# Placing the front of the second unit's recurrence inside the first unit's projection

## The edit

A new step, `wst`, at the start of an even layer sends the chunk weights, which `sgu_in` did before. `gw` of the second unit, which loads its gate weights, moves from behind the first unit's projections to the end of the first unit's recurrence. In the first unit's recurrence the fillers (modulation groups in layer 0, w2 groups in layer 2) move from u to n, ahead of the second gates. The second unit's recurrence becomes a generator, `other`, of which four parts (x, c, g, n) go into `oproj` of block 0 and one (c) behind `oproj` of block 1; its input tile is loaded ahead of the SGU mix. Fewer w1 groups go with the remaining parts, and two parts of a LayerNorm go with each of them instead of one: 52 of the 64 groups are placed by the end of the second unit's projection, where it was 59, so that 12 follow it instead of 5 (13 and 6 with the one behind its last group).

```diff
--- before.py
+++ after.py
@@ -246,16 +246,16 @@
 
 
 
-    def lru(l, u, txa, tga):
+    def lru(l, u, tiles):
 
 
         bs = BLOCKS[u]
 
         def xa(c4):
             for b in bs:
-                o.step("xa", l, c4, b, txa, o.bank("xa.copy", l, c4, b))
+                o.step("xa", l, c4, b, tiles[0], o.bank("xa.copy", l, c4, b))
             if c4 == 3:
-                o.release(txa, "xa", l, 3, bs[-1])
+                o.release(tiles[0], "xa", l, 3, bs[-1])
 
         def conv(c4):
             if u == 0:
@@ -306,9 +306,9 @@
             yield "c", p
             if p:
                 for b in bs:
-                    o.step("ga", l, p - 1, b, tga, o.bank("ya", l, p - 1, b))
+                    o.step("ga", l, p - 1, b, tiles[1], o.bank("ya", l, p - 1, b))
                 if p == 4:
-                    o.release(tga, "ga", l, 3, bs[-1])
+                    o.release(tiles[1], "ga", l, 3, bs[-1])
             yield "i", p
             if p < 3:
                 o.step("xcb", l, u, p + 1)
@@ -345,20 +345,19 @@
 
 
         j = l // 2
+        o.step("wst", l)
         if l:
             o.step("gw", l, 0)
         else:
             o.step("xb", tiles[0])
-        tu = tv = None
-        gv = None
-        for at, p in lru(l, 0, *tiles):
+        tu = tv = gv = None
+        for at, p in lru(l, 0, tiles):
             if at in ("n", "q"):
                 flush_z()
                 sums(2)
-            if l and ((at, p) in (("c", -1), ("i", 0)) or (at == "u" and p < 4)):
+            if l and ((at, p) in (("c", -1), ("u", 0)) or (at == "n" and p < 4)):
                 next(filler, None)
-            if not l and at == "u" and p < 4:
-                next(filler, None)
+            if not l and at in ("n", "u") and p < 4:
                 next(filler, None)
             if (at, p) == ("n", 4):
                 o.step("sgrow1", l, o.bank("sgrow.rs", l))
@@ -377,6 +376,7 @@
                 if l:
                     norm_later(2 * l - 1, 2)
                 o.step("sgu_in", l)
+                o.step("gw", l, 1)
                 tu = o.load("w_in_ab", j, 2)
                 wo0 = o.load("w_out_ab", j, 0)
             if p == 4 and at in ("n", "c"):
@@ -391,22 +391,43 @@
         if not l:
             for kc in range(KC):
                 o.step("h0", kc, 1)
-        w1t[0] = o.load("ffn_w1", l, 0)
+        tiles = [o.load("w_in_ab", j, 0), None]
         trickle(len(xq), 0)
         for _ in sgu_mix(l, 0, tu):
             drive(background, 2)
-        w1t[1] = o.load("ffn_w1", l, 1)
+        w1t[0] = o.load("ffn_w1", l, 0)
         o.step("g2b2", 0, l, 3, 2 * l)
-        txa = tga = None
-        for b in BLOCKS[0]:
-            for dc in oproj(l, b):
-                if b == 1 and dc == 3:
-                    o.release(wo0, "op", l, 1, 3)
-                    txa = o.load("w_in_ab", j, 0)
-                if b == 1 and dc == 7:
-                    o.release(wo1, "op", l, 1, 7)
-                    tga = o.load("w_in_ab", j, 1)
-        o.step("gw", l, 1)
+        while background:
+            drive(background)
+        other = lru(l, 1, tiles)
+        gv = got = None
+
+        def mixer_part():
+
+            nonlocal gv, got
+            at, p = next(other)
+            if at == "u":
+                trickle(2, 1)
+            if at == "n" and p > 1:
+                if got:
+                    ada_use(*got)
+                if p < 4:
+                    got = ada_load(l + 1)
+                else:
+                    gv = sgu_v(l, 1, o.load("w_in_ab", j, 3))
+            return at, p
+
+        for dc in oproj(l, 0):
+            if dc in (0, 2, 5, 7):
+                mixer_part()
+        for dc in oproj(l, 1):
+            if dc == 3:
+                o.release(wo0, "op", l, 1, 3)
+                w1t[1] = o.load("ffn_w1", l, 1)
+            if dc == 7:
+                o.release(wo1, "op", l, 1, 7)
+                tiles[1] = o.load("w_in_ab", j, 1)
+        mixer_part()
 
         def w1_stream():
             queue = [(0, 0), (1, 0), (0, 1), (1, 1)] + [(fq, b) for fq in range(2, 8) for b in BLOCKS[0]]
@@ -431,27 +452,21 @@
         def more(n):
             for _ in range(n):
                 next(w, None)
-                drive(background, 1)
-
-        gv = got = None
-        for at, p in lru(l, 1, txa, tga):
-            more({"x": 2, "c": 2, "g": 1, "n": 2, "i": 1, "q": 1, "u": 1}[at] if p < 4 else 1)
-            if at == "u":
-                trickle(2, 1)
-            if at == "n" and p > 1:
-                if got:
-                    ada_use(*got)
-                if p < 4:
-                    got = ada_load(l + 1)
-                else:
-                    tv = o.load("w_in_ab", j, 3)
-                    gv = sgu_v(l, 1, tv)
+                drive(background, 2)
+
+        more(4)
+        for i in range(4):
+            at, p = mixer_part()
+            more(1)
+        while (at, p) != ("u", 4):
+            at, p = mixer_part()
+            more(2 if at == "n" else 1)
         trickle(len(xq), 1)
         tu = o.load("w_in_ab", j, 2)
         for _ in gv:
             more(1)
         wo0 = o.load("w_out_ab", j, 0)
-        for _ in sgu_mix(l, 1, tu):
+        for i, _ in enumerate(sgu_mix(l, 1, tu)):
             more(1)
         wo1 = o.load("w_out_ab", j, 1)
         wout[l] = [wo0, wo1]
@@ -1501,7 +1516,7 @@
                 if l:
                     q.wait_ge(*hid_read(l - 1, u))
                 q.run(e.dma_start(out=areas[u].gwt.rearrange("p g c n -> p (g c n)"), in_=lru_w[l // 2])).then_inc(*q.mark("in_gates%d" % u, "gw", l, u, by=16))
-            elif k == "sgu_in":
+            elif k == "wst":
                 l, = a
                 if l:
                     q.wait_ge("mx", l - 2, 3, 2)
```

## The program it belongs to

```python
for l in range(DEPTH):
    sh1, sc1, g1, sh2, sc2, g2 = ada_mod(cond, w_ada[l], b_ada[l])
    h = x * (1 + sc1) + sh1
    if l % 2 == 0:
        xa, ga, ub, vb = jnp.split(h @ w_in_ab[j], 4, axis=-1)
        # conv of width 4, gates r and i (64x64 per head), u, scan, both directions
        ya, h_f, h_b = lru_mixer(xa, ga, j, ...)
        yb = sgu_mixer(ub, vb, sgu_ln_g[j], sgu_ln_b[j], sgu_ws[j], sgu_bs[j])
        mix = jnp.concatenate([ya, yb], axis=-1) @ w_out_ab[j]
    else:
        mix = fourier_mixer(h) @ w_out_c[j]
    x = layer_norm(DEEPNORM_ALPHA * x + g1 * mix, ln_g[l, 0], ln_b[l, 0])
    h = x * (1 + sc2) + sh2
    f = jnp.square(jax.nn.relu(h @ ffn_w1[l])) @ ffn_w2[l]
    x = layer_norm(DEEPNORM_ALPHA * x + g2 * f, ln_g[l, 1], ln_b[l, 1])
```

## Baseline

| | |
|---|---|
| time, median of 3 runs | 2213.11 us (2208.14 to 2213.72) |
| the profiled execution's own time | 2216.98 us |
| its span on the slowest core (core 0) | 2215.4 us |
| spans of the 8 cores | 2184.8 to 2215.4 us |
| TensorE busy | 1999.9 us, 90% |
| VectorE, ScalarE, GpSimd busy | 51%, 38%, 9% |
| mean granted TensorE clock, core 0 | 0.941 |

### One profiled run, no edit

How to read it: one execution, slowest core, us unless ns; L and a number is a source line. 1 busy time by engine, 2 the same in 40 slices (tenths; PEclk the granted TensorE clock), 3 DMA queues, 4 the chain that set the end, 5 groups by cost and what they waited for, 6 DMA issues and landing times.

```text
span 2215.4 us, 26710 instructions; the slowest of 8 cores (2184.8 to 2215.4 us)
## 1 busy us (share of the span) xinstructions
PE 1999.9 (90%) x11280; PEld 964.7 (44%) x11280; DVE 1121.0 (51%) x1725; ACT 841.6 (38%) x1304; POOL 201.5 (9%) x257
## 2 busy tenths in 40 slices
PE   1679799899999999999887879989999898999997
PEld 0234344344454544444433434434444454444446
DVE  0686675541237465322687667555123556542226
ACT  1673673320025453310376457433001445332014
POOL 0002001100000310000011110010000022000000
PEclk9879889899998999999998998999999898999998
DMA  9782367375653047693543325936547302332212
GB/s 196 136 143 46 60 112 135 59 131 87 105 152 81 1 80 111 105 146 55 86 76 56 61 48 95 152 59 126 93 86 190 76 6 38 58 58 50 46 29 106
DMA packets 31887, 195.88 MB, mean 88 GB/s; under 512 B 3580, under 2 KB 6164, under 8 KB 11032
## 3 DMA queue, kind: packets, MB, share of 16 engines
q0 software_dynamic: 23040, 163.85, 43.9%
q1 hardware_dynamic: 8728, 30.33, 4.0%
HBM read 351.64 MB, written 6.34 MB: 162 GB/s over the span
## 4 chain that ended last, share of the span: by engine, by line
PE 75%; DVE 12%; DMA 5%; ACT 5%; issue 2%; SPq 0%; POOL 0%; another core or an unknown queue 0%; ACTq 0%; DVEq 0%
PE pb L885 74%; DVE XS L1219 5%; DMA XS<-xin 2%; ACT BIG L1062 2%; DVE BIG L1227 2%; DMA RING<-w_ada 2%; DVE XS L1227 1%; DVE BIG L1350 1%; PE pb L1026 1%; ACT HB L1062 1%; DVE BIG L1219 1%; ACT BIG L1065 1%; DVE BIG L1224 1%; DMA BIG<-lru_w 1%; ACT L1062 1%
## 5 line engine op out<-in xcount | busy, mean ns | idle before, releaser
L885 PE MATMUL pb<-HB,RING 128*128 128x512 bf16 x3648 | 870.2, 398 | 65.3 <-ACT HB L1062 39.7
L885 PE MATMUL pb<-BIG,RING 128*128 128x512 bf16 (+1 forms) x3968 | 864.2, 375 | 11.4 <-ACT BIG L1065 7.8
L885 PEld LDWEIGHTS pb<-HB,RING 128*128 128x128 bf16 x3648 | 366.3, 101 | 538.1 <-issue 120.0
L885 PEld LDWEIGHTS pb<-BIG,RING 128*128 128x128 bf16 x3968 | 383.6, 99 | 433.3 <-issue 11.0
L1227 DVE SCALAR_TENSOR_TENSOR BIG<-pb,BIG 128x512 bf16<-128x512 f32 x384 | 264.0, 691 | 345.5 <-ACT BIG L1062 344.9
L1227 DVE SCALAR_TENSOR_TENSOR XS<-pb,MOD,XS 128x512 f32<-128x512 f32 (+1 forms) x196 | 144.2, 739 | 543.9 <-PE pb L885 543.7
L1062 ACT ACTIVATE BIG<-pb 128x512 bf16<-128x512 f32 (+1 forms) x432 | 254.8, 596 | 422.0 <-PE pb L885 405.1
L1062 ACT ACTIVATE HB<-XS 128x512 bf16<-128x512 f32 (+1 forms) x196 | 121.8, 622 | 697.7 <-DVE XS L1227 684.9
L1219 DVE TENSOR_TENSOR XS<-XS,pb 128x1024 f32<-128x1024 f32 (+1 forms) x200 | 231.7, 1173 | 12.8 <-PE pb L1026 10.0
L1062 ACT ACTIVATE HB<-XS,B2T,G2T 128x512 bf16<-128x512 f32 x168 | 127.1, 804 | 67.8 <-DVE XS L1219 67.8
L885 PE MATMUL pb<-BIG 128*128 128x512 bf16 (+4 forms) x472 | 113.7, 373 | 35.4 <-ACT BIG L1062 16.6
(11 more groups left out here) (77 smaller groups left out, 888.4 us busy)
## 6 DMA issues: line engine op xcount, KB each, us to landing
RING<-ffn_w POOLq DMA_DIRECT2D x82, 1024.0 KB, 9.7
RING<-w_ada POOLq DMA_DIRECT2D x48, 1024.0 KB, 13.3
RING<-w_in_ab POOLq DMA_DIRECT2D x16, 1024.0 KB, 10.2
RING<-w_out_ab POOLq DMA_DIRECT2D x8, 1024.0 KB, 10.9
BIG<-pd SPq DMA_DIRECT2D x4, 2048.0 KB, 17.5
BIG<-w_out_c SPq DMA_DIRECT2D x4, 2048.0 KB, 8.4
XS<-xin SPq DMA_DIRECT2D x8, 512.0 KB, 46.4
yout<-XS SPq DMA_DIRECT2D x8, 512.0 KB, 2.8
```

The lines of the kernel that those rows point to most:

```text
L885: return q.run(e.matmul(out, lhsT=lhsT, rhs=rhs, start=start, stop=stop, **kw))
```

## Timing with the edit

Change in run time: -1.5%.

The kernel now takes 2176.24 us (median of 4 runs, 2171.26 to 2177.92), against 2211.24 us before (4 runs, 2208.14 to 2213.72). The ratio is 0.9845, with a 95% interval of 0.982 to 0.9869: 35 us faster. Executions in which the cores of a die ran some per cent longer at a clearly lower granted clock are left out of the ratios and of the times compared here.

A forecast was written before the change was run, and what follows sets the result against it. TensorE was taken to bound the kernel where the change acts, its idle time being the gain. Terms 5 + 4 + 3 + 12 + 4 - 6 = 22 us gave 2191 us, between 2176 and 2208.

The forecast's parts named there:

- moved loads and a moved front shorten the wait behind block 1's projection: Behind block 1's projection, earlier loads and the recurrence's front inside block 0's projection save 4 us (third layer) and 3 us (first).
- the w2 groups moved in the first recurrence are worth nothing: Ahead of the second gates, w2 groups fill TensorE's idle time in a stage set by ScalarE and VectorE; nothing counted.
- The hole behind block 2's projection closes in both even layers: Behind block 2's projection, seven more kept w1 groups fill TensorE's 6.4 us idle time in both even layers: 12 us gained.
- the clock gives back 4 us: In the hole behind block 2's projection the granted clock was 0.56; closing holes spares such stretches: 4 us gained.
- The chunk weights sent at the third layer's start: In the third layer, sending them early removes a 7.87 us TensorE wait; 5 us counted, as the recurrence's engines may lag.
- contention of the front with block 0's evictions: In block 0's projection, the recurrence's front competes with the evictions: 3 us lost.
- modulation tiles left bare: Modulation tiles have fewer groups in front of them: 3 us lost.
- The named way to a slower kernel: Loads issued in order no longer hide: two modulation-tile transfers per even layer bare for some 8 us each, about 2220 us.

## Afterwards

### Why the prediction was right, and where its sum was short

The prediction was faster, 2191 us, by a sum of 22 us; it came out at 2176.24 us, 35 us faster than before. The direction and the main place were right; the size was short by more than a third, and the time lies at the very edge of the range (from 2176). Two of its steps failed: that moved loads and a moved front shorten the wait behind block 1's projection, and that the w2 groups moved in the first recurrence are worth nothing.

The main cause is the seven w1 groups per even layer that are kept for behind the second unit's projection (a group is 8 matmuls that depend on nothing nearby). Before, TensorE idled there for 6.6 and 6.9 us (median of the cores) until the last block was normalised. With the groups given back to the recurrence, and everything else of the change left in, the stretches from the first unit's SGU to the first w2 matmul took 579.5 us over both layers, against 557.2 us with the change and 579.8 us before it: 22.3 us, nearly two thirds of the gain. Put alone into the kernel before, the same seven groups saved 16.1 us in these stretches; the other 6 us need the rest of the change beside them.

Point by point:

- The hole behind block 2's projection closes in both even layers, 12 us, and the clock gives back 4 us: right in kind and too small, 16 us said, 22.3 us measured. The idle time was sized well (6.4 us twice, 13.5 us in sum of the medians). The clock was not: seven groups more are 12.1 us of work, but TensorE's busy time in this stretch rose only from 72.1 to 79.7 us, as the granted clock went from 0.93 to 1.00. So 4.5 us per layer, 9 us in all, came from matmuls that no longer ran at the lower level, beside the 13.5 us of idle time. This term of the clock was the one mis-sized: 4 us said, 9 us measured. The Trainium skill, in "TensorE: Matmul & The Clock Gate" (What's actually happening), says that the clock has two levels and is set by how busy TensorE was of late; the trace agrees, with a mean of 0.66 in the hole itself, 0.93 in the 57.6 us behind it and 1.00 where the hole is gone.
- Behind block 1's projection, 7 us over both layers, as the loads go out early and the front of the second unit's recurrence runs in block 0's projection: this step failed. The DMA waits (2.83 us in the first layer, 3.96 and 2.96 us in the third) did go, but other waits took their place: on core 0 in the first layer 1.56 + 2.79 + 1.75 us for evictions and for block 0's norm, and 5.46 us for a cast that queues behind block 1's norm on ScalarE, 11.6 us where 12.2 us stood before. With fronts and loads moved and the groups not kept, nothing was gained (579.5 against 579.8 us). What they are worth shows only together with the kept groups: the kernel before that only keeps the groups took 563.7 us in these stretches, 6.5 us more than the changed one. A recurrence with fewer groups between its steps has less to hide its waits behind: with the groups kept and nothing else changed, TensorE's idle time from the first unit's SGU to the end of block 2's projection grew by 11.3 us over both layers, and in the changed kernel, where a part of the recurrence is already done, by only 2.4 us.
- The chunk weights sent at the third layer's start, 5 us for a wait of 7.87 us: too careful. Sent late again, they cost 9.2 us (median of the cores) in the stretch where they are awaited, with 8.32 us of bare wait on core 0. Nothing else held the SGU's start up for long.
- The w2 groups moved ahead of the second gates count nothing, as ScalarE and VectorE set that stage: this step failed. With them back in their old places the third layer's first recurrence took 85.7 us, against 81.2 us. Of these 4.5 us only 1.2 us are idle time of TensorE; 3.3 us are its busy time, 72.2 against 68.9 us for the same matmuls, at a granted clock of 0.90 against 0.94. If the two other engines set the whole stage, faster matmuls would have saved nothing. Which of the matmuls lie on its path, no run separates.
- Against it 6 us, 3 for contention of the front with block 0's evictions and 3 for modulation tiles left bare: the second did not come. Between the first unit's SGU and the end of block 2's projection TensorE waited for a modulation tile for at most 1.5 us at a time, where it had been up to 2.8 us. The contention by itself no run shows. What did stand against the gain are waits for a w1 tile of up to 3.5 us (up to 2.0 us before), and perhaps 1 to 2 us in layer 0 ahead of the SGU.

In sum, against the one profile of the kernel before: 22.6 us between the first unit's SGU and the first w2 matmul, over both layers, and 12.5 us in the third layer's first recurrence (93.7 to 81.2 us) make the 35 us. The named way to a slower kernel, two transfers left bare for 8 us each in every even layer, did not come.

What stays open: how the 6.5 us divide between the front, the early loads and the LayerNorm parts that now go two at a time, for no run moved one of them alone without baring other waits.

Open too is how much of the 35 us is the change. Four variants gained 6 to 7 us less by their times, beside the kernel before on the same chip, than by their stages beside the one profile of the kernel before: 10 us (4 to 15) against 16.1 with only the groups kept, 7 (0 to 13) against 12.9 with the groups given back, 17 (11 to 22) against 23.0 with the front moved back, 18 (13 to 23) against 25.4 with the chunk weights late. The kernel before took 2201 to 2209 us there, not 2211, and in its profile two cores had a granted clock of 0.941 where the others had 0.95 or more. The changed kernel run again took 2176.84 us against 2209 us, with a ratio (0.9858, 0.9779 to 0.9937) too wide to tell. Taking the 6 to 7 us off the 35, the change is worth some 28 us, an estimate, and nearer to the 22 us of the sum. What the kept groups are worth in the changed kernel does not hang on that profile: 22.3 us by the stages, and 18 us by the times (2194.53 against 2176.24 us).

### What to carry to other kernels

Work that depends on nothing nearby is worth most where TensorE would wait for a norm at the end of a stage: count how many microseconds of it that wait can take and keep just those back from places that are busy already. Price a hole as its idle time and what the slower matmuls around it cost; here the second was two thirds of the first (9 and 13.5 us). Moving a chain's front forward brought nothing alone here (0.3 us), as the same norm still ended the wait, so look at what would be awaited next before counting a removed DMA wait as gain.

### What the runs showed of the hardware

The hole behind the second unit's projection was no long pause but five short ones (1.19, 0.32, 1.89, 1.67 and 1.07 us) with a few matmuls between them. Even so the granted clock fell to 0.66 in those 11.1 us, and it was 0.93 over the next 57.6 us of unbroken work. Windows of core 0, kernel before:

```profile
402.80:414.90 12.10, 12.10 (x79) 6.57 (x76) 5.88 (x12) 5.10 (x8) 2.31 (x3) 1.00 0.65 102
414.90:426.00 11.10, 4.67 (x11) 0.86 (x10) 8.96 (x9) 6.55 (x9) 0.00 (x0) 0.66 0.39 79
426.00:483.60 57.60, 57.60 (x250) 25.27 (x249) 32.31 (x55) 18.51 (x31) 3.71 (x7) 0.93 0.70 123
```

Behind block 1's projection of the changed kernel stands a single pause of 5.46 us. The 10 us slice that holds it has a granted clock of 0.96, but the matmuls behind it run slow: 32 of them take 8.07 us (start 260.52), at a granted clock of 0.84 from 259.69 to 268.42 us, where 32 took 7.07 us later (start 272.18), at 1.00.
